# Silu applied by ScalarE itself instead of a sigmoid on ScalarE and a multiplication on VectorE

**Trace summary.** The page is one execution under the profiler, slowest core; times in us unless marked ns, Lnnn a source line. Parts: engine busy times, 40 slices in busy tenths (PEclk is TensorE's granted clock), DMA queues, the critical chain, the costliest instruction groups (busy, mean ns, idle before and its releaser), DMA issues.

```text
span 2048.1 us, 24920 instructions
## 1 busy us (share of the span) xinstructions
PE 1942.0 (95%) x9157; PEld 1582.7 (77%) x9157; DVE 1242.6 (61%) x2017; ACT 998.8 (49%) x1510; POOL 165.7 (8%) x68
## 2 busy tenths in 40 slices
PE   7899989999999989999999999999889999999996
PEld 6777878888777778887777787888767777878885
DVE  6756664547756674546668566665575685666645
ACT  5445544444445544444543745554446347454543
POOL 0000038300000038400000000000000000000000
PEclk9999999999999999999999999999989999999998
DMA  6443555555444554554533344646434343545562
GB/s 225 126 132 114 175 165 164 185 185 179 138 124 116 182 176 152 183 178 139 179 130 106 119 148 150 193 150 216 154 117 143 119 124 124 164 151 181 178 201 72
DMA packets 167328, 315.20 MB, mean 154 GB/s; under 512 B 12180, under 2 KB 20070, under 8 KB 167080
## 3 DMA queue, kind: packets, MB, share of 16 engines
q1 hardware_dynamic: 166612, 311.87, 48.3%
q10 hardware_dynamic: 596, 1.73, 0.2%
HBM read 312.51 MB, written 1.05 MB: 153 GB/s over the span
## 4 chain that ended last, share of the span: by engine, by line
PE 85%; DVE 8%; ACT 3%; issue 2%; DMA 0%; ACTq 0%; DVEq 0%
PE acc L541 73%; PE mix L513 4%; PE mix L569 2%; DVE lo L1264 1%; PE mix L550 1%; PE mix L770 1%; PE mix L699 1%; ACT junk L988 1%; PE mix L741 1%; PE mix L737 1%; PE mix L728 1%; DVE x L1347 1%; ACT hi L944 1%; PE mix L760 1%; PE mix L557 0%
## 5 line engine op out<-in xcount | busy, mean ns | idle before, releaser
L944 ACT ACTIVATE hi<-raw 128x1024 fp32r<-128x1024 f32 x600 | 634.6, 1061 | 649.3 <-PE acc L541 606.7
L1264 DVE TENSOR_TENSOR lo<-raw,hi 128x1024 fp32r<-128x1024 f32 x536 | 646.7, 1225 | 240.4 <-ACT hi L944 225.4
L541 PE MATMUL acc<-hi,xTh 128*128 128x512 f32 (+3 forms) x1760 | 704.0, 400 | 31.7 <-DVE xTl L1294 11.9
L541 PE MATMUL acc<-lo,xTh 128*128 128x512 f32 (+3 forms) x1760 | 686.2, 390 | 0.0
L541 PE MATMUL acc<-hi,xTl 128*128 128x512 f32 (+3 forms) x1760 | 686.0, 390 | 0.0
L541 PEld LDWEIGHTS acc<-hi,xTh 128*128 128x128 f32 x1760 | 339.8, 193 | 111.8 <-issue 31.4
L541 PEld LDWEIGHTS acc<-hi,xTl 128*128 128x128 f32 x1760 | 339.2, 193 | 68.2
L541 PEld LDWEIGHTS acc<-lo,xTh 128*128 128x128 f32 x1760 | 340.7, 194 | 61.7
L917 POOL TENSOR_TENSOR lo<-raw,hi 128x1024 fp32r<-128x1024 f32 x64 | 165.5, 2611 | 677.8 <-ACT hi L944 677.8
L541 PE MATMUL acc<-hi,hTh 128*128 128x512 f32 x432 | 171.8, 398 | 0.0
L541 PE MATMUL acc<-hi,hTl 128*128 128x512 f32 x432 | 171.2, 396 | 0.0
(11 more groups left out here) (208 smaller groups left out, 1673.6 us busy)
## 6 DMA issues: line engine op xcount, KB each, us to landing
raw<-in_w_in SPq DMA_DIRECT2D x200, 512.0 KB, 3.6
raw<-in_w_ffn_in SPq DMA_DIRECT2D x80, 512.0 KB, 4.5
raw<-in_w_mlp_up SPq DMA_DIRECT2D x64, 512.0 KB, 3.6
raw<-in_w_mlp_down SPq DMA_DIRECT2D x64, 512.0 KB, 4.2
raw<-in_w_ffn_out SPq DMA_DIRECT2D x44, 512.0 KB, 4.4
raw<-in_w_out SPq DMA_DIRECT2D x32, 512.0 KB, 4.2
raw<-in_w_o_gla SPq DMA_DIRECT2D x16, 512.0 KB, 3.6
raw<-in_w_o_attn SPq DMA_DIRECT2D x16, 512.0 KB, 3.7
```

The source lines that it names most:

```text
L541: last = nc.tensor.matmul(out, a[:, t * P:(t + 1) * P], w[:, slot, part, 0:c.n], start=(k == 0 and a is ah and w is L.hi), stop=(k == c.k_ ...
L944: nc.scalar.activation(L.hi[:, slot], L.raw[:, slot], ACT.Copy).then_inc(*n.up("hi_ready"))
L1264: v.tensor_tensor(L.lo[:, slot], L.raw[:, slot], L.hi[:, slot].bitcast(F32), ALU.subtract).then_inc(*n.up("low_by_dve"))
```

**Timings so far.**

| | before |
|---|---|
| time, median of 3 runs | 2049.84 us (2048.13 to 2050.93) |
| profiled execution, its own time | 2049.88 us |
| profiled execution, span | 2048.1 us |
| TensorE matmuls busy | 1942.0 us (95%) |
| VectorE busy | 1242.6 us (61%) |
| ScalarE busy | 998.8 us (49%) |
| GpSimd busy | 165.7 us (8%) |
| mean granted clock | 0.974 |

**Reference program.**

```python
# first block, retention branch (per layer)
return jax.nn.silu(g) * o.astype(g.dtype)             # g: 256 x 512

# second block (per layer)
branch_a = (o_gla * jax.nn.silu(gg)) @ w_o_gla        # gg: 256 x 1024
...
gate, up = jnp.split(rms_norm_2(h, g_ffn_pre) @ w_ffn_in, 2, axis=-1)
h = h + rms_norm_2((jax.nn.silu(gate) * up) @ w_ffn_out, g_ffn_post)   # gate, up: 256 x 2816
```

**Patch.** ScalarE's activation of the silu and glu_gate chunks has the function Silu instead of Sigmoid, and signals at its end that the pair of accumulators is free. VectorE no longer reads these chunks. For a glu_up chunk VectorE waits, before its multiplication, for the drain of the gate chunk ahead of it. The signal between the two engines is gone.

```diff
+    def before(self, c):
+        return self.chunks[self.chunks.index(c) - 1]
...
         elif c.name == "silu":
             act.wait_ge(*n.at("unit_used", c.final + 1))
             for t in range(NT):
-                last = nc.scalar.activation(L.proj[:, t, c.to:c.to + COLS], pair(c)[:, t], ACT.Sigmoid, scale=L.small[:, PRE + t:PRE + t + 1])
-            last.then_inc(*n.up("glu_ready"))
+                last = nc.scalar.activation(L.proj[:, t, c.to:c.to + COLS], pair(c)[:, t], ACT.Silu, scale=L.small[:, PRE + t:PRE + t + 1])
+            last.then_inc(*n.up(f"pair{c.pair}_drained"))
         elif c.name == "glu_gate":
...
             for t in range(NT):
-                last = nc.scalar.activation(L.y[:, t, slot * COLS:slot * COLS + c.n], pair(c)[:, t, 0:c.n], ACT.Sigmoid,
+                last = nc.scalar.activation(L.y[:, t, slot * COLS:slot * COLS + c.n], pair(c)[:, t, 0:c.n], ACT.Silu,
                                             scale=L.small[:, PRE_F + t:PRE_F + t + 1])
-            last.then_inc(*n.up("glu_ready"))
+            last.then_inc(*n.up(f"pair{c.pair}_drained"))
...
     def read_out(c):
-        if c.name in ("gate", "plain", "ple"):
+        if c.name in ("gate", "silu", "glu_gate", "plain", "ple"):
             return
...
-        elif c.name == "silu":
-            dve.wait_ge(*n.next("glu_ready"))
-            for t in range(NT):
-                g = proj[:, t, c.to:c.to + COLS]
-                last = v.scalar_tensor_tensor(out=g, in0=pair(c)[:, t], scalar=col(PRE + t), in1=g, op0=ALU.mult, op1=ALU.mult)
-            drained(last, c)
-        elif c.name in ("glu_gate", "glu_up"):
-            if c.name == "glu_gate":
-                dve.wait_ge(*n.next("glu_ready"))
+        elif c.name == "glu_up":
+            gate = L.plan.before(c)
+            dve.wait_ge(*n.at(f"pair{gate.pair}_drained", gate.turn + 1))
             slot = c.to // 4 % 2
             for t in range(NT):
                 r = y[:, t, slot * COLS:slot * COLS + c.n]
                 last = v.scalar_tensor_tensor(out=r, in0=pair(c)[:, t, 0:c.n], scalar=col(PRE_F + t), in1=r, op0=ALU.mult, op1=ALU.mult)
             drained(last, c)
-            if c.name == "glu_up":
-                tell("rows_ready")
+            tell("rows_ready")
```

More of the change, by code:

```diff
@@ L204 @@
     'gates_ready'         : [2, 0, 0],
-    'glu_ready'           : [18, 0, 0],
     'dve_step'            : [400, 0, 0],
```

**Outcome.** The kernel needs nearly the same time, 0.21% less.

The kernel with the change took 2044.57 us (median of 16 runs, 2042.30 to 2046.26), the kernel before, on the same chips, 2049.04 us (16 runs, 2044.63 to 2050.93). The ratio is 0.9979 with a 95% interval of 0.9971 to 0.9986: 4.5 us, or a fifth of a per cent, faster. The profiled execution took 2044.9 us with a span of 2043.1 us.

What follows compares the result with a forecast made beforehand. The prediction took TensorE to bound the kernel, nearly saturated where the change acts. It took the 1 us allowed from 2049.8 us, giving 2048.8 us, with a range of 2046.0 to 2051.5 us.

Steps and rivals of the forecast that it cites:

- Silu costs what the sigmoid costs: ScalarE's activations of the silu and gate chunks: Silu was assumed to take the sigmoid's 684 ns.
- Some 26 us of VectorE's work leave: VectorE's pass of two instructions on each of 18 chunks goes: 9.0 us from L1466, about 17.5 us from L1474, slightly less.
- Once in each layer of the second block a table load may come in, 2.6 us of ScalarE in idle time: Where a sigmoid gate follows a silu chunk: 2 x 1.28 = 2.6 us on ScalarE, idle nearly half the time.
- The chain in the softmax stage does not go through VectorE's pass: First-block layers: the chain runs through ScalarE's table load (1.28 us) and first activation (0.64 us) to probT, which stays.
- No wait for accumulators in the gated stages, TensorE is busy 99.80 of 100 us: Gated hidden chunks: accumulators come free about 1.5 us sooner, but TensorE is too full to hide a wait for them.
- I allow 1 us in all: Whole kernel: 1 us of total gain, for a few low parts of weights that are split sooner.

**Why the prediction was wrong.**

The prediction was 2048.8 us, with 2046.0 to 2051.5 us as its range; the kernel took 2044.6 us, below it.

**The main cause.** VectorE's instructions that went away let TensorE's work start a little sooner at several places, and the larger part of the gain is that less of this work then ran at 1.2 GHz. Of the difference between the kernels, the means of two profiles each give 5.0 us from 200 us on. Matmuls that started at 1.2 GHz account for 3.2 us of it: they lost 47.0 us against full speed after the change and 50.1 before. Among these 3.2 us is a wait that was shortened by 0.35 us while the clock was low, at the opening of the first gated stage, so the clock's own part is some 2.8 us. The other 1.8 us (9.3 against 11.1) and these 0.35 us are waits of TensorE that went away directly.

That a small shift can be enlarged in this way was shown apart from the change: 0.9 us of repeated matmuls in the first layer cost 3.0 us in the changed kernel (1.8 us by the ratio to the kernel that ran beside it) and 2.9 us in the kernel before, with the mean clock between 590 and 610 us down from 0.91 to 0.74 each time.

It is also why half a change gave nothing. With the silu chunks alone changed the kernel took 2049.29 us and with the gate chunks alone 2049.54 us, beside 2049.20 us for the kernel before. The trace with the silu chunks alone is 2.5 us ahead of the kernel before at 1275 us, as far as that of the whole change, and loses all of it from 1450 us on, where the mean clock from 1450 to 1480 us is 0.89 and that of the whole change 0.94. With the gate chunks alone the clock is 0.89 there too. The one profile with the gate chunks alone is of a run 1.7 us above its median, and 2 us of its loss stand ahead of anything that was changed in it.

**"Silu costs what the sigmoid costs": right.** 680/684/689 ns before and after.

**"Some 26 us of VectorE's work leave": nearly right.** 23.1 us left. The half-wide chunks are shorter, as the prediction said, and instructions in a row overlap (two of 743 ns take 1.41 us), which a count times a duration leaves out.

**"Once in each layer of the second block a table load may come in, 2.6 us of ScalarE in idle time": right.** Two came, at 1283 ns, and ScalarE's busy time rose by 2.9 us; no wait of TensorE was seen to grow by them.

**"The chain in the softmax stage does not go through VectorE's pass": right.** The table load of 1.28 us, the activation of 0.64 us and probT follow one another as before, and no time was gained there.

**"No wait for accumulators in the gated stages, TensorE is busy 99.80 of 100 us": right, but it looked at the wrong resource.** VectorE's pass held up not the accumulators but the low parts of the weights. At the first gate VectorE stood idle for 3.9 us and then worked through its pass before two low parts, and TensorE waited a few tenths. At the half-wide chunks a unit takes TensorE 1.4 us, little more than one low part (1.22 us), and the pass of 0.87 us between them put it behind. The average over 100 us of full-width chunks shows neither. VectorE at a half-wide chunk in the kernel before:

```profile
1382.75 2.35 DVE L1264 TENSOR_TENSOR lo<-raw,hi 128x1024 fp32r<-128x1024 f32 x2
1385.01 0.87 DVE L1474 SCALAR_TENSOR_TENSOR y<-acc,small,y 128x256 f32<-128x256 f32 x2
1385.92 2.36 DVE L1264 TENSOR_TENSOR lo<-raw,hi 128x1024 fp32r<-128x1024 f32 x2
```

And in the kernel after, with four low parts in a row:

```profile
1380.33 4.62 DVE L1266 TENSOR_TENSOR lo<-raw,hi 128x1024 fp32r<-128x1024 f32 x4
```

These four places, two of each kind, held 1.84 us of excess before and 0.83 after. At the half-wide chunks it is the work and not the wait that did it: they held 1.20 us before, 0.61 after, 0.61 with VectorE's wait for ScalarE put back alone, and 1.48 with VectorE working on constants in the old places. At the first gates (0.51 and 0.72 us before, 0.23 and 0.18 after) neither the wait (0.26) nor the work (0.20) brought the loss back by itself, and what the two do together there wasn't tried. The kernel with the wait put back took 2045.21 us, the one with the work on constants 2050.01 us.

**"I allow 1 us in all": the step that failed.** As a sum of direct gains it was too small by some 1.2 us. The 1.0 us of the gated stages is the 1 us allowed, and 0.8 us came in places that the change doesn't touch (0.34 us at the opening of the third layer, 0.50 us at the end, and small ones of both signs). Another 0.35 us came at the opening of the first gated stage. At these three places VectorE had paused ahead of instructions that the change left as they were. Above all it was taken as the whole: the prediction turned a microsecond of TensorE's waits into a microsecond of time, and left out that the clock behind the wait moves too. That term measured some 2.8 us. The Trainium skill, "TensorE: Matmul & The Clock Gate", section "What's actually happening", says that the throttled state is the default and that activity releases it; the traces agree, as in the kernel before the mean clock is 0.83 over the 30 us at the opening of a gated stage, in which TensorE waits for some 5 us, and 1.00 over 100 us within that stage, 99.80 us of them busy.

**What stays open.** Some 1.2 us of direct gain outside the gated chunks coincide with three pauses of VectorE that lie at fixed instruction numbers and moved to other work (next section but one). The kernel with the silu chunks alone changed has none of the three either and took 2049.29 us, so their going isn't enough for the gain. The work on constants brought back VectorE's busy time and two of the three pauses together, so the two aren't told apart there. Why a given shift meets the clock well or badly isn't explained either: two profiles of each kernel agree, but the kernel with the gate chunks alone had 2 us more at 1.2 GHz in a part where it is the kernel before, instruction by instruction. Six repeated matmuls placed in the gated stages settled nothing, as they fell into waits that stood there; that kernel took 2043.55 us.

**What to carry to other kernels.**

When TensorE fills 95% of the time, the few places where it waits for several microseconds can decide what a small change is worth, because its clock is low around them (0.83 and 0.89 here): look at the granted clock and the number of matmuls of each such stretch, before and after, rather than at TensorE's busy time. A forecast for such a kernel needs a range on either side that holds such shifts, here 5 us for some 2 us of waits. Test a small gain in the whole as well as in its parts, for here neither half gained anything that could be measured and both gained 4.5 us. Compare the starts of the same matmuls in two traces as well: a part that changes nothing in the end can have gained microseconds on the way and lost them again. An engine that is idle for a third of the time can still be late at the odd chunk, so the narrow chunks and the first one of a stage need a look of their own.

**What the runs showed of the hardware.**

**A delay is enlarged by the clock.** Four repeated matmuls, 0.9 us, in the first layer cost 3.0 and 2.9 us in two kernels (1.8 us for the first by the ratio to the kernel beside it). In both traces 2.0 us of it stand 280 us on, at a stretch of waits whose mean clock fell from 0.91 to 0.74. It is one place, and the factor of three isn't shown for any other: six repeated matmuls elsewhere cost nothing.

**VectorE pauses for about 0.35 us at fixed instruction numbers.** Counted over all VectorE instructions that the trace records, semaphore instructions included, the kernel before has such pauses ahead of numbers 959, 1215, 1727 and 2751 (670.9, 952.7, 1257.5 and 2005.3 us), and the kernel after has one ahead of 2367 (1713.0 us); all of these lie a multiple of 128 apart. A second profile of the kernel before, and the kernel before with TensorE delayed, have them at the same numbers though their times differ. The other kernels have them at numbers of the same row, and the one with the gate chunks alone changed has two of them 128 apart, at 1727 and 1855. Not every number of the row has one. The change left out 44 of these instructions and so moved the pauses to other work. The one at 2005.3 us stood ahead of a reciprocal that TensorE's wait at the end of the last layer hangs on. Its line in the kernel before:

```profile
2005.31 0.17 DVE L1317 RECIPROCAL small<-small 128x2 f32<-128x2 f32 x1 [0.70 <-ACT small L977]
```

And in the kernel after:

```profile
2001.37 0.17 DVE L1319 RECIPROCAL small<-small 128x2 f32<-128x2 f32 x1 [0.34 <-ACT small L979]
```

0.70 us of idle time before it became 0.34 us, for the same semaphore. The Trainium skill, "Runtime: NRT & Kernel Launch", section "Instruction fetch mechanics", says that an engine's instructions are refilled in blocks of 16 KiB, 256 instructions, and that the cost of crossing into one is mostly hidden. The pauses of the kernel before fit such blocks in their spacing, those 128 apart don't, and that they are refills wasn't shown. If they are, 0.35 us isn't hidden where a serial passage of short instructions meets one.

**Silu and sigmoid don't share a table.** A sigmoid gate that follows a silu chunk has a table load of 1283 ns that it hadn't before; the line of these gates had six loads before and eight after.
